# Routing squares added on GpSimd, and two decay spans computed as small tiles on TensorE

## Chip, cores and metric

The kernel runs on one core of a Trainium2 chip. The metric is device time in microseconds (us) for one execution; the median of three runs is the number that a change is judged by.

## What is computed

Two small decoder models run one after the other on 256 tokens of width 1024 (272 with 16 meta tokens in the first model), in float32.

The first model has two layers. Layer 0 mixes with a short convolution, layer 1 with latent attention, and both end in a two-level mixture of experts. The part that the change touches is the routing ahead of the experts:

```python
h = h + hier_moe(rmsnorm(h, norm_ffn_g[i]), w_grp[i], w_exp[i], ...)
y = xf * lax.rsqrt(jnp.mean(xf * xf, axis=-1, keepdims=True) + NORM_EPS) * g
g_logits = xf @ w_grp ; e_logits = xf @ w_exp      # 8 groups, 8 experts in each
```

So each token needs the sum of the squares of its 1024 channels and 72 logits before its two experts are known.

The second model has two layers, each with a gated linear recurrence (8 heads of 128) beside a sparse attention. In the recurrence the weight between a query t and an earlier key s is a product over channels with a decay in it:

```python
attn = jnp.einsum('bhtk,bhsk,bhtsk->bhts', q_, k_, jnp.exp(b_t - b_s))   # s <= t
```

The kernel computes that triangle by halves. For a span n, keys in the first half of each block of n tokens meet queries in its second half; both are scaled by the decay to the middle of the block, and a plain product of the two gives the weights. Spans 8, 64, 32, 16, 128 and 256 together cover the triangle.

## The kernel before

Every engine has one instruction stream written out by hand, and counting semaphores order them. TensorE's stream is `conv`, `moe(0)`, `mla`, `moe(1)`, two norm sums, `layer2(0)`, `layer2(1)`, and the other engines have functions of the same names. Weights come in units of 1 MB (two loads of 512 KB each, `load_dense`, L427) through a ring of three slots; SyncE (SP) issues a load as soon as TensorE has done with the slot. ScalarE (ACT) copies a unit's rounded upper part (`upper`, L1240), VectorE (DVE) subtracts it to get the rest (`lower_units`, L1691), and TensorE then runs three products for each tile (`mm3`, L565 to L567).

**Routing.** `residual` (L653) makes the eight channel chunks of the mixer's output projection, 24 products each. After each chunk DVE adds it to the hidden state `hT` (L745, recorded at L1711), multiplies it by the norm's gain (L746) and signals `x_gain`; ACT squares it into `mo_squares` (L1287, recorded at L1223) and signals `nrm_sq`. One chunk later TensorE runs `logits(layer, k)` (L613) for it: three products of 72 columns into the logits (L622), and then three of a single column that add the chunk's squares over its 128 channels (L627). All go into one bank of PSUM. The logits of chunks 0 and 1 both come after chunk 2. After chunk 7 TensorE runs `logits` for chunks 6 and 7, closes the sum with a product with zeros (L630) and signals `lg_done`; ACT takes the root, DVE picks the experts.

GpSimd (POOL) has little to do there. Its stream (L1660 to L1671) is `split_chunks` for the mixer's output, which ends before chunk 0 is made, then `split_unit` of a unit that comes after the experts.

**Experts.** In `moe`, 16 quads of four experts go through TensorE, 12 MB each. `load_experts` (L466) loads the first quad and parts of the second during the routing; later loads wait until TensorE has used the place (`used`, L482).

**Recurrence.** In `layer2` TensorE alternates between projection units (`JOBS`, L87) and the products of one span (L1062 to L1077): 16 products for a span below 256, each 128 keys by 128 queries with 128 channels, in two parts of four heads with one signal each (`lv_mm`). DVE makes the scaled keys and queries (`decay`, L2053, and L2147 to L2156; signal `lv_kq`). For spans 64, 32, 128 and 256 ACT copies only the block's part, keys of a first half and queries of a second half, out of PSUM (`gather`, L1494 to L1509); for 8 and 16 DVE does so with a mask (L2089). All 16 products of a span below 256 are full squares, whatever part of them is read. The jobs with span 128 also hold a first product of the compressed attention (`c1`, L1023), already run as four column tiles of 30 output channels side by side.

Of the kernel before, what the change touches and what calls it, by code (L numbers as in the profile page):

```python
# [16 lines left out]
ALU = mybir.AluOpType  # L17
# [3 lines left out]
P = 128  # L21
D = 1024
DC = D // P
META = 16
SEQ = 256
T = META + SEQ
TT = 3
# [10 lines left out]
SLOT = 32  # L38
ROUNDS = -(-T // SLOT)
QU = 12  # L40
QP = QU // 2
TWICE = PAIRS_OF_SLOTS
MLA_SCALE = 192.0 ** -0.5
# [4 lines left out]
CHUNK = 64  # L48
# [52 lines left out]
SPANS = (NEAR, 64, 32, 16, P, SEQ)  # L101
# [99 lines left out]
def build(nc, h_in, consts_in, vecs_in, dense, experts, out):  # L201
    with ExitStack() as ctx:
# [32 lines left out]
        psum = ctx.enter_context(nc.psum_tensor("banks", [P, 8, 512], F32))  # L235
        flat = psum[:, :, :].rearrange("p b n -> p (b n)")

        def C(name):
            a, n = CONST_AT[name]
            return consts[:, a:a + n]  # L240
# [36 lines left out]
        def upper_of(slot):  # L277
# [4 lines left out]
        nrm_sq, nrm_sum, nrm_root, nrm_out = (sem(n) for n in ("nrm_sq", "nrm_sum", "nrm_root", "nrm_out"))  # L282
# [10 lines left out]
        b2 = {n: sem(f"b2_{n}") for n in (  # L293
            "lb_d lb_e pj_done pj_copied ng_done gate_ready sig_done lin_ready ln_done lv_d lv_e lv_kq lv_mm lv_at "
            "av_done o_copied osq osum olog oroot o_h rope_done kp_ready crope_done cs_ready ce_done c1_exp c1_ready z_ready "
            "sc_done mx_ready e_done p_ready pt_done pta_copied ptb_copied pv_done o_n "
            "wo_done wo_copied x_new n_new oh_hi oh_lo on_hi on_pool at_zero g_hi").split()}
# [37 lines left out]
        mo_squares = arena[:, a.at - DC * T:a.at].rearrange("p (c t) -> p c t", c=DC)  # L335
        mo_xs, mo_st, mo_stw, mo_sw = a(DC, P), a(TT, 4, SLOT), a(TT, 4, SLOT), a(TP)
# [42 lines left out]
        b_g, b_k, b_b, b_ke, b_qe = (a(HEADS, SEQ) for _ in range(5))  # L379
# [176 lines left out]
        def _(pe):  # L556
            t = Turns(pe)
            n_unit, n_tile, n_split = 0, 0, 0

            def mm(o, lhsT, rhs, k, n):  # L560
                return pe.matmul(o, lhsT, rhs, start=(k == 0), stop=(k == n - 1))  # L561
# [51 lines left out]
            def logits(layer, k):  # L613


                if k == 0:
                    pe.wait_ge(moe_sem[layer]["sw_ready"], 1)
                    mm(psum[:, 0, 0:TT * 73], C("ident"), mo_sw[:, 0:TT * 73], 0, 2)
                wr = V(f"wr{layer}").rearrange("p (k n) -> p k n", k=8)
                t.next(route["x_gain"])  # L620
                for i in range(TT):
                    pe.matmul(psum[:, 0, i * 72:i * 72 + 72], mo_n[:, k, i * P:i * P + P], wr[:, k, :],  # L622
                              start=False, stop=False)
                t.next(nrm_sq)
                for i in range(TT):
                    n = min(P, T - i * P)
                    m = pe.matmul(psum[0:n, 0, TT * 72 + i:TT * 72 + i + 1], mo_squares[:, k, i * P:i * P + n], C("ones")[:, 0:1],  # L627
                                  start=False, stop=False)
                if k == 7:
                    m = mm(psum[:, 0, 0:TT * 73], C("ident"), mo_sw[:, 0:TT * 73], 1, 2)  # L630
                return m

            def first_two(src, banks):

# [317 lines left out]
            def layer2(layer):  # L952
# [91 lines left out]
                for k in range(8):  # L1044
                    m = mm3(psum[0:24, 4, 0:SEQ], both(wng, k, every), both(b_ns, k, every), k, 8)
# [4 lines left out]
                for i in range(2):  # L1050
                    m = pe.transpose(psum[:, 5, i * 24:i * 24 + 24], gate_rows[:, i * P:i * P + P], C("ident")[0:24, 0:24])
# [4 lines left out]
                for job in range(len(JOBS)):  # L1056
                    for m in ON_PE[job]:
                        make(*m)
                    if job == len(SPANS):
                        break  # L1060

                    for part in range(2):  # L1062
                        heads = range(4 * part, 4 * part + 4)
                        if job:
                            pe.wait_ge(b2["lv_at"], 2 * len(SPANS) * layer + 2 * job - (part == 0))
                        if SPANS[job] == SEQ and part == 0:
                            pe.wait_ge(b2["pj_copied"], n_tile - 3)
                            keep_clock((n_tile - first_tile) % 4, 1)
                        t.next(b2["lv_kq"])
                        for h in heads:  # L1070
                            if SPANS[job] == SEQ:
                                m = mm(flat[:, 2048 + h * P:2048 + h * P + P], b_ke[:, h, 0:P], b_qe[:, h, P:SEQ], 0, 1)
                                continue
                            for i in range(2):
                                at = 2048 + (2 * h + i) * P
                                m = mm(flat[:, at:at + P], b_ke[:, h, i * P:i * P + P], b_qe[:, h, i * P:i * P + P], 0, 1)
                        m.then_inc(b2["lv_mm"], 1)  # L1077

                def scores(h):
# [29 lines left out]
                for h in range(HEADS):  # L1109
                    v = [b_v[:, h // 2, i, (h % 2) * P:(h % 2) * P + P] for i in range(2)]  # L1110
                    at = 2048 + h * SEQ
                    mm(flat[:, at:at + P], v[0], b_at[:, 2 * h, :], 0, 1)
                    mm(flat[:, at + P:at + SEQ], v[0], b_ax[:, h, :], 0, 2)
                    m = mm(flat[:, at + P:at + SEQ], v[1], b_at[:, 2 * h + 1, :], 1, 2)
# [4 lines left out]
                for i in (2, 3, 0, 1):  # L1119
                    m = mm(psum[:, 4 + i, :], C("ones"), b_d[:, i * 512:i * 512 + 512], 0, 1)  # L1120
# [32 lines left out]
                for h in range(HEADS):  # L1153
                    g, n = h // 4, HEADS * layer + h
# [5 lines left out]
                    for br in range(2):  # L1160
# [4 lines left out]
                        m = pe.transpose(psum[0:NCMP, b, 3 * P:4 * P], n_cs[:, br, h * NCMP:h * NCMP + NCMP], C("ident"))  # L1165
# [40 lines left out]
            for c in range(DC):  # L1206
                t.next(nrm_sq)
                m = mm(psum[:, 2, 0:SEQ], g_squares[:, c, :], squares[:, c, 0:SEQ], c, DC)
# [403 lines left out]
        @block.gpsimd  # L1612
        def _(gp):
            t = Turns(gp)

            def lower(lo, whole, hi):

                return gp.tensor_tensor(lo, whole, hi, ALU.subtract)  # L1618

            def split_unit(n):  # L1620

                slot = PLAN[n][0]
                for half, at in enumerate(unit_halves):
                    gp.wait_ge(w_hi, 2 * n + half + 1)
                    lower(ring_parts[:, whole_of(slot), at], ring[:, whole_of(slot), at], ring_parts[:, upper_of(slot), at])\
                        .then_inc(w_ready, 1)

            def layer2(layer):
                if layer:
                    gp.wait_ge(b2["ng_done"], 2 * layer)  # L1630
                else:
                    t.next(b2["n_new"], DC)
                gates, hi = V(f"wng{layer}"), wng_hi[:, :]
                gp.tensor_copy(hi, gates).then_inc(b2["g_hi"], 1)
                t.next(b2["g_hi"])
                lower(V(f"wng{layer}", vecs_parts), gates, hi).then_inc(b2["g_hi"], 1)
                t.next(b2["g_hi"])
                if layer:
                    gp.wait_ge(b2["av_done"], layer)
                gp.memset(wide(b_at), 0.0).then_inc(b2["at_zero"], 1)  # L1640
                for h in range(HEADS):
                    if h in HGRN_AT:
                        t.next(b2["oh_hi"])
                        at = slice(2 * HGRN_AT[h], 2 * HGRN_AT[h] + 2)
                        lower(b_ohs[1][:, at, :], b_p[:, F_HZ + at.start:F_HZ + at.stop, :], b_ohs[0][:, at, :])\
                            .then_inc(b2["oh_lo"], 1)
                    t.next(b2["on_hi"])
                    lower(b_ons[1][:, h, :], b_p[:, F_NZ + h, :], b_ons[0][:, h, :]).then_inc(b2["on_pool"], 1)
                t.next(b2["on_pool"], HEADS)
                for c in range(1, DC - 1):  # L1650
                    gp.wait_ge(b2["wo_copied"], DC * layer + c + 1)
                    gp.tensor_tensor(b_qe[:, 0, :], b_qe[:, 0, :], b_qe[:, c, :], ALU.add).then_inc(b2["on_pool"], 1)
                    t.next(b2["on_pool"])

            def split_chunks(parts, whole, chunks, done=None):
                for c in chunks:
                    t.next(done or x_hi)
                    lower(parts[1][:, c, :], whole[:, c, :], parts[0][:, c, :]).then_inc(x_lo, 1)

            t.next(const_in, 32)  # L1660
            t.next(late_in, 48)
            for n, x in small.items():
                at = SMALL_AT.get(n, (0,))[0]
                gp.tensor_copy(x[:, :], whole_small[:, at:at + P] if n in SMALL else C(n)).then_inc(small_set, 1)
            t.next(x_hi, DC)
            split_chunks(cv_ys, cv_yt, range(DC))
            split_unit(CONV_UNITS)
            split_chunks(ml_os, ml_o, range(HEADS), ml["o_ready"])
            split_unit(FIRST_2)
            layer2(0)  # L1670
            layer2(1)  # L1671
# [726 lines left out]
```

## Time and profile before

| | |
|---|---|
| time, median of 3 runs (lowest, highest) | 1809.59 us (1806.28, 1810.71) |
| time of the profiled execution | 1804.95 us |
| its span in the profile | 1803.2 us |
| TensorE busy, VectorE, ScalarE, GpSimd | 90%, 46%, 35%, 4% |
| data moved | 527.5 MB, mean 293 GB/s |

A float32 product leaves two records of a matmul (and of a weight load) in the trace, so a count of 32 in a row is 16 products. A matmul's duration holds its way through the array; the next one can start before it ends, so the time that a run of them takes is read from start to start.

### The profile page before, as it was taken

What the parts mean: (1) busy time and instruction counts of PE and PEld (TensorE: products, weight loads), DVE (VectorE), ACT (ScalarE), POOL (GpSimd) and SP (SyncE); (2) the same over time, 40 slices, a digit from 0 to 9 for tenths busy, and PEclk for the clock granted to TensorE, in tenths of its full rate; (3) what the DMA queues carried; (4) which work ended last, traced back from release to release, by engine and by line L of the source; (5) the groups of instructions that cost most, each with busy time, mean ns of one, the idle gap of its engine ahead of it and who ended that gap; (6) DMA issues with size and microseconds to landing.
All of it is one profiled execution on the core that took longest, in us unless ns stands there. A gap on an engine that the chain in (4) does not pass through costs nothing.

```text
span 1803.2 us, 30057 instructions
## 1 busy us (share of the span) xinstructions
PE 1620.8 (90%) x12258; PEld 1212.1 (67%) x12258; DVE 822.8 (46%) x1495; ACT 638.7 (35%) x1159; POOL 68.9 (4%) x70
## 2 busy tenths in 40 slices
PE   8999878787879989988878787999999999999997
PEld 8985434343435878543434343599998989999897
DVE  5752121212124754222121212388866656886664
ACT  4431111111112653111010111266557646655763
POOL 0100000000001010000000000100001110000111
PEclk9999999989999999999998999999999999999999
DMA  7878999999999535999999999945542344454232
GB/s 265 315 269 362 427 429 429 427 429 428 428 429 424 200 117 210 386 427 430 427 428 430 427 429 429 379 141 164 186 142 94 115 143 141 164 185 144 94 109 103
DMA packets 62011, 527.50 MB, mean 293 GB/s; under 512 B 7009, under 2 KB 7265, under 8 KB 36833
## 3 DMA queue, kind: packets, MB, share of 16 engines
q1 hardware_dynamic: 61920, 526.22, 73.2%
q8 instruction: 66, 1.08, 0.2%
q14 instruction: 25, 0.20, 0.0%
HBM read 525.15 MB, written 1.05 MB: 292 GB/s over the span
## 4 chain that ended last, share of the span: by engine, by line
PE 56%; DMA 36%; DVE 6%; ACT 1%; issue 1%; SPq 0%; DVEq 0%
DMA ring<-experts 35%; PE banks L561 11%; PE banks L565 11%; PE banks L567 10%; PE banks L566 10%; PE banks L766 7%; PE banks L743 2%; PE banks L784 2%; DVE arena L1711 1%; DVE ring_parts L1691 1%; DMA ring<-dense 1%; PE banks L622 1%; DVE hT L1836 1%; PE banks L627 0%; PE banks L1023 0%
## 5 line engine op out<-in xcount | busy, mean ns | idle before, releaser
L565 PE MATMUL banks<-arena_parts,ring_parts 128*128 128x256 f32 (+1 forms) x1444 | 416.5, 288 | 8.8 <-ACT arena L1236 4.4
L567 PE MATMUL banks<-arena_parts,ring_parts 128*128 128x256 f32 (+1 forms) x1444 | 409.1, 283 | 0.0
L566 PE MATMUL banks<-arena_parts,ring_parts 128*128 128x256 f32 (+1 forms) x1444 | 408.7, 283 | 0.0
L561 PEld LDWEIGHTS banks<-arena 128*128 128x128 f32 (+1 forms) x2416 | 309.7, 199 | 52.8 <-issue 40.9
L561 PE MATMUL banks<-arena 128*128 128x128 f32 (+5 forms) x2416 | 341.1, 296 | 1.2 <-ACT arena L1236 0.7
L766 PE MATMUL banks<-ring,arena 128*32 128x512 f32 x1536 | 205.9, 663 | 114.0 <-DMA ring<-experts 114.0
L1691 DVE TENSOR_TENSOR ring_parts<-ring,ring_parts 128x1024 fp32r<-128x1024 f32 x204 | 244.3, 1231 | 98.8 <-ACT ring_parts L1236 86.5
L565 PEld LDWEIGHTS banks<-arena_parts,ring_parts 128*128 128x128 f32 x1444 | 272.8, 189 | 18.9 <-issue 7.3
L1236 ACT ACTIVATE ring_parts<-ring 128x1024 fp32r<-128x1024 f32 x208 | 215.3, 1055 | 174.8 <-DMA ring<-dense 172.9
L566 PEld LDWEIGHTS banks<-arena_parts,ring_parts 128*128 128x128 f32 x1444 | 273.1, 189 | 0.1
L567 PEld LDWEIGHTS banks<-arena_parts,ring_parts 128*128 128x128 f32 x1444 | 272.6, 189 | 0.0
L1236 ACT ACTIVATE arena<-banks 128x256 f32<-128x256 f32 (+10 forms) x394 | 161.9, 447 | 262.9 <-PE banks L777 160.7
L1880 DVE TENSOR_TENSOR arena<-arena,banks 128x256 f32<-128x256 f32 x32 | 13.5, 421 | 497.8 <-ACT arena L1313 497.8
L1313 ACT ACTIVATE arena<-banks 128x256 f32<-128x256 f32 x32 | 12.3, 383 | 547.9 <-PE banks L766 547.9
L766 PEld LDWEIGHTS banks<-ring,arena 128*32 128x32 f32 x1536 | 43.7, 114 | 238.1 <-DMA ring<-experts 160.2
L743 PE MATMUL banks<-arena 128*128 128x272 f32 x544 | 159.5, 417 | 32.2 <-DVE hT L1836 27.6
L743 PEld LDWEIGHTS banks<-arena 128*128 128x128 f32 x544 | 87.2, 188 | 110.8 <-DVE hT L1836 76.0
L1836 DVE TENSOR_TENSOR hT<-hT,banks 128x272 f32<-128x272 f32 x272 | 115.9, 436 | 40.4 <-PE banks L743 38.1
L784 PE MATMUL banks<-arena 128*32 128x512 f32 x1024 | 116.5, 595 | 0.0
L1887 DVE COPY arena<-banks 128x512 f32<-128x512 f32 x32 | 22.1, 691 | 111.7 <-PE banks L784 111.7
L784 PEld LDWEIGHTS banks<-arena 128*32 128x32 f32 x1024 | 30.0, 109 | 62.8 <-issue 62.8
L1618 POOL TENSOR_TENSOR arena_parts<-arena,arena_parts 128x272 fp32r<-128x272 f32 (+2 forms) x40 | 41.1, 1030 | 677.4 <-ACT arena_parts L1236 583.4
(229 smaller groups left out, 1502.0 us busy)
## 6 DMA issues: line engine op xcount, KB each, us to landing
ring<-experts SPq DMA_DIRECT2D x96, 2048.0 KB, 24.4
arena<-experts SPq DMA_DIRECT2D x79, 2048.0 KB, 23.0
ring<-dense SPq DMA_DIRECT2D x224, 512.0 KB, 4.9
consts_x<-experts SPq DMA_DIRECT2D x16, 2048.0 KB, 25.3
arena<-experts SPq DMA_DIRECT2D x2, 1024.0 KB, 8.5
consts_x<-consts_in SPq DMA_DIRECT2D x2, 1024.0 KB, 16.2
vecs<-vecs_in SPq DMA_DIRECT2D x1, 1125.5 KB, 12.7
hT<-h_in SPq DMA_DIRECT2D x2, 544.0 KB, 4.5
```

The source lines that it names most:

```text
L561: return pe.matmul(o, lhsT, rhs, start=(k == 0), stop=(k == n - 1))
L565: pe.matmul(o, lhsT[0], rhs[0], start=(k == 0), stop=False)
L566: pe.matmul(o, lhsT[0], rhs[1], start=False, stop=False)
L567: return pe.matmul(o, lhsT[1], rhs[0], start=False, stop=(k == n - 1))
L743: pe.matmul(psum[:, banks[c % len(banks)], 0:T], mo_y[:, c * P:c * P + P], mo_sw[:, 0:T], start=True, stop=True).then_inc(s["cmb_done"], 1)
L766: m = pe.matmul(psum[32 * e:32 * e + 32, 3, :], mo_xs[:, k, 32 * e:32 * e + 32], w[:, e, :], start=(k == 0), stop=(k == 7), tile_position= ...
L784: m = pe.matmul(psum[32 * e:32 * e + 32, 4 + half_, :], mo_ht[:, k, 32 * e:32 * e + 32], w[:, e, :], start=(k == 0), stop=(k == 1), tile_p ...
L1236: return act.activation(o, i, ACT.Copy)
L1618: return gp.tensor_tensor(lo, whole, hi, ALU.subtract)
L1691: v.tensor_tensor(ring_parts[:, whole_of(slot), at], ring[:, whole_of(slot), at], ring_parts[:, upper_of(slot), at], ALU.subtract).then_in ...
L1836: v.tensor_tensor(hT[:, c, :], hT[:, c, :], psum[:, banks[c % len(banks)], 0:T], ALU.add).then_inc(s["add_done"], 1)
L1887: v.tensor_copy(mo_y[:, 512:1024], psum[:, 5, :]).then_inc(s["yd_ready"], 1)
```

## The change

In routing, TensorE keeps the 72-column products where they are but no longer runs the one-column products after each chunk. GpSimd gets a new function `sum_squares`: it adds the squares of chunks 1 to 6, one after the other, onto chunk 0's, each add waiting for ACT's square of its chunk. After the logits of chunk 7 TensorE waits for the six adds and runs three one-column products on the sum, then waits for ACT's last square and runs three on chunk 7. In `layer2`, spans 64 and 128 are computed as tiles of only the keys and queries that are read: for span 128 one product of 64 keys by 64 queries for each half and head (16), for span 64 two of 32 by 32 (32), at column positions 0 and 64 of the array.

```diff
+SQUARES_DONE = (8, 3 * 8 + 2 + 3)
@@ logits(layer, k)
-                t.next(nrm_sq)
-                for i in range(TT):
-                    n = min(P, T - i * P)
-                    m = pe.matmul(psum[0:n, 0, TT * 72 + i:TT * 72 + i + 1], mo_squares[:, k, i * P:i * P + n], C("ones")[:, 0:1],
+                if k < 7:
+                    return
+                for c, sem, count in ((0, b2["on_pool"], DC - 2), (DC - 1, nrm_sq, DC)):
+                    t.next(sem, count)
+                    for i in range(TT):
+                        n = min(P, T - i * P)
+                        pe.matmul(psum[0:n, 0, TT * 72 + i:TT * 72 + i + 1], mo_squares[:, c, i * P:i * P + n], C("ones")[:, 0:1],
                                   start=False, stop=False)
-                if k == 7:
-                    m = mm(psum[:, 0, 0:TT * 73], C("ident"), mo_sw[:, 0:TT * 73], 1, 2)
-                return m
+                return mm(psum[:, 0, 0:TT * 73], C("ident"), mo_sw[:, 0:TT * 73], 1, 2)
@@ layer2, products of a span
+                            n = SPANS[job]
                             for i in range(2):
                                 at = 2048 + (2 * h + i) * P
-                                m = mm(flat[:, at:at + P], b_ke[:, h, i * P:i * P + P], b_qe[:, h, i * P:i * P + P], 0, 1)
+                                if n < CHUNK:
+                                    m = mm(flat[:, at:at + P], b_ke[:, h, i * P:i * P + P], b_qe[:, h, i * P:i * P + P], 0, 1)
+                                    continue
+                                for first in range(0, P, n):
+                                    keys, queries = slice(first, first + n // 2), slice(first + n // 2, first + n)
+                                    m = pe.matmul(flat[keys, at + queries.start:at + queries.stop],
+                                                  b_ke[:, h, i * P + keys.start:i * P + keys.stop],
+                                                  b_qe[:, h, i * P + queries.start:i * P + queries.stop],
+                                                  start=True, stop=True, tile_position=(0, first))
@@ GpSimd
+            def sum_squares(layer):
+                for c in range(1, DC - 1):
+                    gp.wait_ge(nrm_sq, SQUARES_DONE[layer] + c + 1)
+                    gp.tensor_tensor(mo_squares[:, 0, :], mo_squares[:, 0, :], mo_squares[:, c, :], ALU.add).then_inc(b2["on_pool"], 1)
+                    t.next(b2["on_pool"])
             split_chunks(cv_ys, cv_yt, range(DC))
+            sum_squares(0)
             split_unit(CONV_UNITS)
             split_chunks(ml_os, ml_o, range(HEADS), ml["o_ready"])
+            sum_squares(1)
             split_unit(FIRST_2)
```

## Rows read from the trace of the kernel before

**Rows 1.** Page, the chain that ended last, by engine.

```profile
PE 56%; DMA 36%; DVE 6%; ACT 1%; issue 1%; SPq 0%; DVEq 0%
```

**Rows 2.** Windows: length, busy us of each engine, granted clock, DMA share, GB/s.

```profile
98.00:126.00 28.00, 28.00 (x235) 27.66 (x234) 11.37 (x22) 5.53 (x11) 0.00 (x0) 1.00 0.59 207
188.00:540.00 352.00, 282.38 (x1991) 145.30 (x1984) 71.69 (x156) 44.79 (x72) 0.00 (x0) 0.95 1.01 428
1220.00:1323.00 103.00, 103.00 (x962) 101.19 (x960) 86.57 (x113) 60.50 (x103) 0.00 (x0) 1.00 0.53 177
```

**Rows 3.** Windows of 4 us at the start of the expert stream, both layers.

```profile
138.00:142.00 4.00, 4.00 (x37) 2.13 (x40) 1.12 (x2) 1.88 (x2) 0.00 (x0) 1.00 0.01 2
...
726.00:730.00 4.00, 4.00 (x39) 1.46 (x37) 1.12 (x2) 1.88 (x2) 0.00 (x0) 1.00 0.28 61
```

**Rows 4.** Timeline, layer 0, the last squares and logits: start, us, engine.

```profile
118.67 0.43 ACT L1223 ACTIVATE arena<-hT 128x272 f32<-128x272 f32 x1 [3.92 <-DVE hT L1711]
122.97 0.68 PE L627 MATMUL banks<-consts_x,arena 128*128 128x1 f32 x6
123.03 0.36 DVE L1746 TENSOR_SCALAR arena<-hT,vecs 128x272 f32<-128x272 f32 x1
123.58 0.89 PE L622 MATMUL banks<-vecs,arena 128*128 128x72 f32 x6
124.31 0.68 PE L627 MATMUL banks<-consts_x,arena 128*128 128x1 f32 x6
124.92 0.64 PE L561 MATMUL banks<-arena,consts_x 128*128 128x219 f32 x2
```

**Rows 5.** Groups by form, GpSimd: count, busy us, mean ns, idle before.

```profile
L1652 POOL TENSOR_TENSOR arena<-arena 128x256 f32<-128x256 f32 x12 | 10.1, 844 | 51.8 <-ACT arena L1236 51.5
```

**Rows 6.** Timeline, layer 0: DVE beside GpSimd, and chunk 2's gain.

```profile
93.63 1.35 POOL L1618 TENSOR_TENSOR arena_parts<-arena,arena_parts 128x272 fp32r<-128x272 f32 x1 [2.25 <-ACT arena_parts L1236]
94.26 1.80 DVE L1691 TENSOR_TENSOR ring_parts<-ring,ring_parts 128x1024 fp32r<-128x1024 f32 x1
...
99.18 2.35 DVE L1691 TENSOR_TENSOR ring_parts<-ring,ring_parts 128x1024 fp32r<-128x1024 f32 x2
102.95 0.36 DVE L1746 TENSOR_SCALAR arena<-hT,vecs 128x272 f32<-128x272 f32 x1
104.95 0.78 PE L622 MATMUL banks<-vecs,arena 128*128 128x72 f32 x6
```

**Rows 7.** Timeline around span 64 (first three rows) and span 128 of layer 0.

```profile
1254.91 3.73 PE L561 MATMUL banks<-arena 128*128 128x128 f32 x32
1258.40 0.36 PE L565 MATMUL banks<-arena_parts,ring_parts 128*128 128x256 f32 x1
1258.85 2.36 DVE L1691 TENSOR_TENSOR ring_parts<-ring,ring_parts 128x1024 fp32r<-128x1024 f32 x2 [4.37 <-PE banks L561]
...
1302.77 1.08 PE L1023 MATMUL banks<-ring,arena 128*30 128x128 f32 x32
1303.78 3.84 PE L561 MATMUL banks<-arena 128*128 128x128 f32 x32
1307.37 0.36 PE L565 MATMUL banks<-arena_parts,ring_parts 128*128 128x256 f32 x1
```

**Rows 8.** Durations of the narrow tiles of L1023 (ns, least, median, most).

```profile
L1023 PEld LDWEIGHTS banks<-ring,arena x256: 103/108/108, 1270.0 to 1635.3; 128*30 128x30 f32 x128
L1023 PE MATMUL banks<-ring,arena x256: 272/273/296, 1270.0 to 1635.4; 128*30 128x128 f32 x128
```

**Rows 9.** Timeline: the unit after span 128, its lower part on DVE and its first product.

```profile
1310.91 2.36 DVE L1691 TENSOR_TENSOR ring_parts<-ring,ring_parts 128x1024 fp32r<-128x1024 f32 x2
1313.09 0.28 PE L565 MATMUL banks<-ring_parts,arena_parts 128*128 128x256 f32 x1
...
1626.93 2.36 DVE L1691 TENSOR_TENSOR ring_parts<-ring,ring_parts 128x1024 fp32r<-128x1024 f32 x2
1628.77 0.28 PE L565 MATMUL banks<-ring_parts,arena_parts 128*128 128x256 f32 x1
```

## Prediction

> **What bounds the kernel now.** I read the chain that ended last first, then windows by stage, then timelines of the places that the diff touches. The chain is TensorE for 56% and expert loads for 36% [rows 1], and the windows say where each rules. In the stretch ahead of the first routing TensorE is busy for all 28 us while the loads run at a share of 0.59; from 188 to 540 us the loads are full (1.01, 428 GB/s) and TensorE waits; while the spans of the recurrence are computed TensorE is busy for all 103 us again [rows 2]. All edits are in stretches of the first and third kind, where a product less is time less, as long as nobody else was just as late.
>
> The expert stream could swallow what routing gains: its bytes are fixed. But before it begins the DMA engines stand idle, share 0.01 from 138 to 142 us in layer 0 and 0.28 from 726 to 730 us in layer 1 [rows 3], since the next load waits for TensorE to free the first place. A routing that ends earlier starts the stream earlier, and all that follows it.
>
> **Routing: removed.** The three one-column products of a chunk cost 0.61 us, from 122.97 to the next logits at 123.58 [rows 4]. They go for chunks 0 to 5, in a stretch where TensorE never waits: 6 x 0.61 = 3.66 us. Chunk 6's go too, but next are chunk 7's logits, and these need its gain, which DVE ends at 123.03 + 0.36 = 123.39 [rows 4]. With a signal's way they start at about 123.55 instead of 123.58: 0.03 us. Before, the removed products just covered that wait.
>
> **Routing: added.** At the end three products on the sum stand ahead of those on chunk 7: 0.61 us (124.31 to 124.92) [rows 4], all on the path. GpSimd's six adds: a 128x256 add of the same kind took 844 ns on average [rows 5], at 272 columns 0.9 us; a subtraction of 272 columns took 1.35 us at worst [rows 6]. They come one for each chunk, 4.35 us apart before and 3.7 us after. The last one waits for chunk 6's square, which ends at 118.67 + 0.43 = 119.10; its result is wanted 5 us later, when the logits of chunk 7 are through at 124.31 [rows 4]. The adds cost TensorE nothing, and would only if GpSimd were 3 us late at the end. Nothing of GpSimd's is queued behind them that is due before the experts end. No DMA is moved: the loads that wait for a chunk come earlier with it.
>
> **A wait that becomes near.** GpSimd's first add falls beside DVE's lower part of a unit, 99.18 to 101.53, ahead of chunk 2's gain, which ends at 103.31. Its logits start at 104.95, after the change at about 104.95 - 2 x 0.61 = 103.73: 0.42 us of slack are left [rows 6]. When GpSimd ran for 1.35 us beside such an operation, DVE took 1.80 us for what takes 1.18 (half of 2.35) [rows 6], so 0.6 us late, a wait of 0.2 us; in layer 1 I take 0.1. Routing: 3.66 + 0.03 - 0.61 = 3.1 us for each of two layers, less 0.3: **5.9 us**.
>
> The Trainium skill (SBUF — State Buffer, "SBUF: two separate sides") says that a DVE operation with two SBUF inputs and a GpSimd operation that reads SBUF lock each other out for a whole instruction. By it DVE would be late by a whole add of 0.9 us, and the wait 0.5 us: routing 5.4 us or so. The rows show a delay of under half of GpSimd's time, and I keep to them.
>
> **Spans 64 and 128: what goes.** Sixteen full squares take 1258.40 - 1254.91 = 3.49 us for span 64 and 1307.37 - 1303.78 = 3.59 us for span 128 [rows 7], 0.11 us for each of 32 records.
>
> **What comes.** The trace has no 32- or 64-wide tile with so few columns. The nearest row is the compressed attention's: 30-wide tiles, 128 columns, 32 records on four tiles side by side in 1303.78 - 1302.77 = 1.01 us [rows 7], so eight rounds of 0.126 us. Span 64: 64 records on two tiles are 32 rounds of 32 columns. Scaled by columns a round is 0.032 us, 1.0 us in all; if the two tiles do not run side by side, 2.0 us; if a round costs as much as one of 128 columns, 4.0 us. Span 128: 32 records of 64 columns on one tile, half of 0.11 us each, 1.8 us; at worst 0.126 each, 4.0. To this I add 0.4 us for going into the narrow tiles and out again at span 64, by the row that is nearest: the squares behind the narrow tiles take about 0.1 us longer than behind full ones, and loads ahead of them aren't covered. At span 128, which has such a change already, 0.1. I take 1.4 + 0.4 and 1.8 + 0.1: 1.7 us less at each span.
>
> **What of it stays.** At span 64 DVE is idle for 4.37 us until TensorE's second part is done [rows 7], so DVE moves with TensorE, and so do the loads, which are issued as TensorE frees places: 1.7 us pass on. Span 128 is tighter. The unit after next begins at 1313.09, and DVE ends the first half of its lower part about 1310.91 + 1.18 = 1312.09: 1.0 us of slack, 0.66 in layer 1 (1628.77 against 1628.11) [rows 9]. DVE is busy without a break from 1302 on, so it does not move with span 128. With a signal's way of 0.06 us the gain is cut to 0.9 and 0.6 us. Later steps (ACT's exponentials, the loads, the heads) are set off by TensorE and follow. Recurrence: 2 x 1.7 + 0.9 + 0.6 = **4.9 us**.
>
> **The sum.** 5.9 + 4.9 = 10.8 us off the profiled execution's 1804.95 us. That execution lies 4.6 us under the median of the three runs, 1809.59, and I take the same 10.8 from the median: 1798.8 us. Bounds: routing 5.0 to 6.3, recurrence 0 (all rounds dear: 4.0 + 0.4 is even more than 3.49) to 6.4 (1.0 us at span 64).
>
> **Rivals.**
> - *The small products give nothing.* A fixed cost per record takes back what the columns save: 32 rounds at 0.11 us. For it: no row has so few columns in narrow tiles. Against it: rounds of 0.126 us carry four records. Only routing is left: 1809.6 - 5.9 = 1803.7 us.
> - *The stream swallows routing.* The loads end no earlier. For it: the stage is bound by them. Against it: the idle stretch ahead of the stream [rows 3]. 1809.6 - 4.9 = 1804.7 us.
> - *Slower: narrow tiles do not hide their loads.* If in spans 64 and 128 each load waits for the matmul before it and the matmul for its load, a round costs a load of 0.108 us and a matmul of 0.272 [rows 8], less the columns that are missing (three quarters and half of 0.109): 0.30 and 0.33 us. That is 9.6 and 10.4 us for the two spans in place of 3.49 and 3.59, 12.9 us a layer, 25.8 in both, and with routing's 5.9 back 1829.5 us. It decides from a round of about 0.157 us on, where the spans lose routing's 2.95 us a layer. Against it: rounds of 0.126 us are shorter than load and matmul together. The Trainium skill (TensorE: Matmul & The Clock Gate, "What overlaps and what doesn't") says that a weight load overlaps a running matmul only where the row group differs, and all these tiles use the same rows; by that rule this rival would hold. The rounds of rows 7 and 8 contradict it.
> - *It doesn't do what it says.* If GpSimd's chain were late, the wait on it takes the place of the products; with six adds of 1.35 us that start only at 119.1, TensorE would wait until 127.2 instead of 124.3, and routing gains nothing. Against it: five of the adds have their inputs 4 us and more earlier.
>
> **How the numbers follow.** From no change a measurement can tell 0.3%, 5.4 us here. Both parts as forecast: 0.64. Small products worth nothing: 0.14, and at 5.9 us it falls on both sides of the bound, mostly the faster one. Stream or GpSimd swallow routing: 0.10, the same. Loads not hidden: 0.05, slower. The rest, 0.07, is a wait that I do not see: the same. Faster 0.64 + 0.11 = 0.75, same 0.20, slower 0.05. The range has at its low end 12.7 us (6.3 + 6.4) and 2 us of spread of a median, 1794.5, and at its high end the case without routing, 1804.7 to 1805.
>
> **What would show it.** Routing: `lg_done` about 3 us earlier from chunk 0 on in both layers, three products on the sum without idle time ahead of them, GpSimd's last add over 2 us earlier; the expert stream starts as much earlier. Recurrence: span 64 at about 1.8 us, span 128 at 1.9, and an idle time of TensorE for DVE ahead of the unit after next, 0.7 to 1.1 us. The prediction is wrong if spans take over 3 us, if TensorE waits for GpSimd, or if the first expert load after the routing does not move.

## The result and the profile after

| | before | after |
|---|---|---|
| median of 4 runs (lowest, highest) | 1810.15 us (1806.28, 1812.97) | 1792.97 us (1792.04, 1794.28) |
| time of the profiled execution, span | 1804.95, 1803.2 us | 1794.28, 1792.5 us |

The ratio is 0.991, with a 95% interval of 0.989 to 0.993. Forecast were 1798.8 us and a range from 1794.5 us: the change gave more than the range allowed, by 1.5 us. One execution, in experiment 11, took 3131.79 us, and no trace here shows why; the ratio there leaves it out.

**Routing.** The timeline of the changed kernel in layer 0 (start, duration, engine, line; in brackets the idle time before an instruction and what ended it), from GpSimd's first add to the end of the logits; the third row is the second of the two DVE operations of the first, by itself:

```profile
99.47 2.94 DVE L1711 TENSOR_TENSOR ring_parts<-ring,ring_parts 128x1024 fp32r<-128x1024 f32 x2
99.69 1.63 POOL L1670 TENSOR_TENSOR arena<-arena 128x272 f32<-128x272 f32 x1 [4.43 <-ACT arena L1234]
...
100.60 1.80 DVE L1711 TENSOR_TENSOR ring_parts<-ring,ring_parts 128x1024 fp32r<-128x1024 f32 x1
...
103.82 0.36 DVE L1766 TENSOR_SCALAR arena<-hT,vecs 128x272 f32<-128x272 f32 x1
104.23 0.30 PEld L623 LDWEIGHTS banks<-vecs,arena 128*128 128x128 f32 x2 [0.30 <-DVE arena L1766]
...
116.60 0.76 POOL L1670 TENSOR_TENSOR arena<-arena 128x272 f32<-128x272 f32 x1 [2.90 <-ACT arena L1234]
119.02 0.78 PE L623 MATMUL banks<-vecs,arena 128*128 128x72 f32 x6
120.11 0.89 PE L623 MATMUL banks<-vecs,arena 128*128 128x72 f32 x6 [0.31 <-DVE arena L1766]
120.83 1.35 PE L631 MATMUL banks<-consts_x,arena 128*128 128x1 f32 x12
122.11 0.64 PE L562 MATMUL banks<-arena,consts_x 128*128 128x219 f32 x2
```

The six products on the sum and on chunk 7 (12 records) start at 120.83, right behind the logits that start at 120.11. GpSimd's last add had ended at 117.36, 3.5 us earlier: nobody waits for it. From the first logits to the close of the sum at 122.11 it is 22.47 us (from 99.64), where it was 25.65 (99.27 to 124.92, [rows 4]). At 104.23 TensorE waits 0.30 us for the gain of chunk 2, which is the near wait of the prediction: DVE's lower part beside the first add took 2.94 us in place of 2.35 [rows 6].

Behind the close the trace shows something that the edit did not ask for. From 122.76 to 126.17 TensorE's granted clock is 0.50, which is 1.2 GHz in place of 2.4 (a window in it: length, busy us of each engine, granted clock, DMA share, GB/s):

```profile
122.80:126.00 3.20, 3.20 (x17) 3.20 (x16) 2.38 (x10) 1.89 (x4) 0.00 (x0) 0.50 0.97 415
```

Ahead of it TensorE had run the 12 one-column records, the close and the first transposes of the tokens. In this window transposes start 0.21 us apart in place of 0.11, and the first expert product comes 14.79 us behind the close, where it is 14.53 in the kernel before and in experiment 3. The second trace of the changed kernel has the same dip; experiments 3, 8 and 11, with the same routing code, do not have it, so the edit alone does not bring it.

**Spans.** The same view at span 64 (first three rows) and at span 128 with the unit after next, layer 0:

```profile
1251.47 1.21 PE L1084 MATMUL banks<-arena 128*32 128x32 f32 x64
1252.61 0.39 PE L566 MATMUL banks<-arena_parts,ring_parts 128*128 128x256 f32 x1
1252.89 2.36 DVE L1711 TENSOR_TENSOR ring_parts<-ring,ring_parts 128x1024 fp32r<-128x1024 f32 x2 [2.55 <-PE banks L1084]
...
1296.87 1.08 PE L1025 MATMUL banks<-ring,arena 128*30 128x128 f32 x32
1297.88 2.08 PE L1084 MATMUL banks<-arena 128*64 128x64 f32 x32
1299.88 0.38 PE L566 MATMUL banks<-arena_parts,ring_parts 128*128 128x256 f32 x1
...
1305.22 2.36 DVE L1711 TENSOR_TENSOR ring_parts<-ring,ring_parts 128x1024 fp32r<-128x1024 f32 x2
1306.51 0.39 PE L566 MATMUL banks<-ring_parts,arena_parts 128*128 128x256 f32 x1 [0.73 <-DVE ring_parts L1711]
```

Read from start to start, span 64 takes 1.14 us (1251.47 to 1252.61) where it took 3.49 [rows 7], and span 128 2.00 us where it took 3.59. At 1306.51 stands the new idle time of TensorE for DVE that was forecast, ahead of the unit after next.

**The chain** of the changed kernel, by engine:

```profile
PE 52%; DMA 38%; DVE 8%; ACT 1%; issue 1%; SPq 0%; DVEq 0%
```

TensorE's share falls from 56% [rows 1], and those of the loads and of DVE rise by 2 points each. On the two pages the experts' loads stay at 35%, and those of the dense weights go from 1% to 2%: what is left outside the experts hangs more on weights and lower parts. The windows at the start of the expert stream (length, busy us by engine, granted clock, DMA share, GB/s), 2.55 us earlier in layer 0 and 4.26 in layer 1, by which the first expert product is earlier:

```profile
135.45:139.45 4.00, 4.00 (x37) 2.14 (x40) 1.12 (x2) 1.88 (x2) 0.00 (x0) 1.00 0.03 6
721.74:725.74 4.00, 4.00 (x39) 1.46 (x37) 1.12 (x2) 1.88 (x2) 0.00 (x0) 1.00 0.10 25
```

As in [rows 3], the loads are all but idle in them: the stream starts as much earlier as the routing ends.

**Stage by stage.** Starts of TensorE's products in the traces, taken as differences (us); "again" is the same kernel in a second series, the first two experiments below:

| stage | before | before again | after | after again |
|---|---|---|---|---|
| start to first logits | 99.27 | 99.61 | 99.64 | 98.83 |
| routing 0: first logits to first expert product | 40.18 | 40.19 | 37.26 | 37.34 |
| experts 0 | 435.74 | 437.46 | 437.20 | 438.31 |
| routing 1 | 40.17 | 40.17 | 36.84 | 36.84 |
| experts 1 | 435.67 | 435.65 | 435.68 | 435.49 |
| end of experts 1 to first compressed product (span 64) | 107.66 | 108.33 | 106.00 | 105.87 |
| third to fourth compressed product (span 128) | 16.16 | 16.59 | 15.58 | 15.47 |
| end of layer 0's heads to first compressed product (span 64) | 167.96 | 168.11 | 165.93 | 165.97 |
| third to fourth compressed product (span 128) | 16.16 | 16.16 | 15.22 | 15.24 |

The experts of layer 0, which nothing touches, take anything from 435.5 to 438.3 us in the 14 traces of this study, in no clear order by edit. Before's profiled execution is among the short ones, after's is 1.46 us longer. Between these two the stages with edits are 11.5 us shorter and the others together 0.8 us longer, so that the 10.67 us between the two executions lie near the forecast 10.8 by chance.

### The profile page after: what moved, and what is told of

Read it like the earlier page. It is cut to its first block, busy times and chain, and to the rows that moved or that the text cites. A ratio compares the mean times of both kernels' runs of the same rounds, so it can differ in the third digit from the quotient of the medians.

```text
span 1792.5 us, 30065 instructions
## 1 busy us (share of the span) xinstructions
PE 1606.0 (90%) x12250; PEld 1197.1 (67%) x12250; DVE 824.1 (46%) x1495; ACT 639.4 (36%) x1159; POOL 81.6 (5%) x82
## 4 chain that ended last, share of the span: by engine, by line
PE 52%; DMA 38%; DVE 8%; ACT 1%; issue 1%; SPq 0%; DVEq 0%
DMA ring<-experts 35%; PE banks L562 10%; PE banks L566 10%; PE banks L568 9%; PE banks L567 9%; PE banks L768 7%; DMA ring<-dense 2%; PE banks L745 2%; PE banks L786 2%; DVE ring_parts L1711 1%; DVE arena L1731 1%; DVE hT L1856 1%; PE banks L623 0%; DVE arena L1737 0%; ACT ring_parts L1247 0%
## 5 line engine op out<-in xcount | busy, mean ns | idle before, releaser
L562 PEld LDWEIGHTS banks<-arena 128*128 128x128 f32 x2288 | 293.5, 198 | 52.2 <-issue 39.2
L562 PE MATMUL banks<-arena 128*128 128x128 f32 (+4 forms) x2288 | 324.4, 296 | 1.2 <-ACT arena L1247 0.5
L745 PEld LDWEIGHTS banks<-arena 128*128 128x128 f32 x544 | 87.3, 188 | 110.7 <-DVE hT L1856 75.9
```

The lines of the kernel that those rows point to most:

```text
L745: pe.matmul(psum[:, banks[c % len(banks)], 0:T], mo_y[:, c * P:c * P + P], mo_sw[:, 0:T], start=True, stop=True).then_inc(s["cmb_done"], 1)
```

## Experiments

Each kernel was timed in five rounds beside before's on the same chip; rows and stages are of its profile. Diffs show the line that matters.

**1 and 2. Both kernels again**, no edit.

> The kernel before, unchanged. It shows how far two sets of runs of one kernel lie apart on one chip. Theory A (the edits are worth the 10.8 us that their terms give, as the two profiled executions say, and the 17 us between the medians hold some 6 us of spread between executions of the kernel before): ratio 1.000 within 0.002, and single runs spread over 4 us or more. Theory B (the edits are worth 17 us in an execution without a profile): ratio 1.000, single runs within 2 us.

> The changed kernel, unchanged, on the same chip as the run before. Theory A: 10 to 12 us under the kernel before (ratio 0.9934 to 0.9945). Theory B: 16 to 18 us under it (ratio 0.990 to 0.991).

Before again 1807.98 us against 1808.56, ratio 0.9994 (0.9984 to 1.0004), single executions from 1804.60 to 1810.01: the spread that Theory A has. After again 1794.0 us, ratio 0.992 (0.9903 to 0.9936): 14.6 us less, the interval reaching from 11.6 to 17.5. That lies between the two theories. The stages with edits in the table sum to 12.4 us: routing 2.9 + 3.33; span 64 2.3 in each layer, by the means of the six traces at its old cost and of the six in which narrow tiles are all that differs there (108.14 to 105.84, 168.14 to 165.81); span 128 0.75 + 0.85, from 16.16 to 15.41 and 15.31, the means of four traces (the two above, experiments 4 and 6). So the edits were worth more than the 10.8 us forecast, by the interval and by the stages. The interval does not exclude 17 us, but the stages show no more than 12.4.

**3. Routing alone** (the diff's parts in `logits` and GpSimd, full squares for the spans).

> Only the routing part of the change. Theory A: 5.5 to 6.5 us under the kernel before, with the first logits product of each expert layer's end moved by 2.6 and 3.3 us as in the changed kernel. Theory B, with the missing 6 us in the routing: 11 to 12 us under it; with them in the spans: 6 us.

1799.19 us, 9.4 less, ratio 0.9952 (0.9936 to 0.9968). The routings took 36.95 and 36.85 us, 6.5 less than before: by the stages Theory A. The 9.4 lie between the theories, and the rest of them within the interval (5.8 to 11.6 us).

**4. Spans alone** (the diff's part in `layer2`).

> Only the spans part. Theory A: 4.5 to 5.5 us under the kernel before; span 64 at 1.14 us in place of 3.5 and span 128 at about 2, as in the changed kernel. Theory B with the missing 6 us in the spans: 10 to 11 us under it.

1800.86 us, 7.7 less, ratio 0.9953 (0.9936 to 0.9969). Both halves add up to 17.1 us where the whole gave 14.6; the intervals, 2.9 us to either side, cover that. The stages of span 64 took 105.84 and 165.91 us, those of span 128 15.32 and 15.45, as in the whole: some 6.1 us by the stages, more than Theory A's 4.5 to 5.5 and far from Theory B's 10.

**5. Span 64 alone**, the diff's part in `layer2` in before's kernel with its condition changed.

```diff
-                                if n < CHUNK:
+                                if n != CHUNK:
```

> Before's kernel with span 64 alone as small tiles. Theory A (the size of span 64 was set too low): the 64 records take 1.14 us, as in the profile of the changed kernel, in place of 3.49 us, and all of that passes on, since DVE waited over 4 us there: 2.35 us in each layer, 4.7 us by the stage (from the last product of the experts, or the heads of the layer before, to the next compressed product), 4.7 us off the median, give or take 2 us of spread. Theory B (the prediction's sizes hold and the rest of the surplus is spread of the expert loads): 1.7 us in each layer, 3.4 us by the stage.

1801.71 us against 1806.95, 5.2 less, ratio 0.9968 (0.9958 to 0.9979). The stages took 105.84 and 165.64 us: 2.3 and 2.5 less than in the traces with full squares, 4.8 in all. Theory A holds: all of span 64's 2.35 us passes on, 0.65 us a layer more than forecast.

**6. Span 128 alone** (`n != P` in the same place).

> Before's kernel with span 128 alone as small tiles. The products take 2.0 us in place of 3.6, as in the changed kernel. Theory A (DVE's lower part of the unit after next caps the gain): the stage behind it is shorter by 0.6 to 1.0 us in each layer, with an idle time of TensorE for DVE of 0.5 to 1.0 us, 1.2 to 2.0 us off the median. Theory B (no cap; DVE follows): 1.6 us in each layer, 3.2 us off the median.

1805.93 us, ratio 0.9994 (0.9985 to 1.0003): by the timing alone nothing clear, and at most 2.7 us. The trace shows 15.29 and 15.33 us between the compressed products where there were 16.16, 1.7 us in all of the 3.2 that TensorE saves there. The row behind, the unit after next:

```profile
1311.63 0.39 PE L565 MATMUL banks<-ring_parts,arena_parts 128*128 128x256 f32 x1 [0.43 <-DVE ring_parts L1700]
```

Theory A: DVE caps it, as the prediction had it (0.9 and 0.6); the idle time is a little shorter than either expected.

**7. Fewer columns without narrow tiles.** Every product of spans 64 and 128 keeps its 128 keys and loses half of its queries.

```diff
+                                ...
+                                o, q = (x.rearrange("p (k t) -> p k t", t=n)[:, :, n // 2:]
+                                        for x in (flat[:, at:at + P], b_qe[:, h, i * P:i * P + P]))
+                                m = mm(o, b_ke[:, h, i * P:i * P + P], q, 0, 1)
```

> Before's kernel, spans 64 and 128 with all 128 keys of a block, but only the queries that are read: 32 records of 64 columns each over the whole array, none in narrow tiles. Theory A (the columns set the time of a record down to this width, at the 0.0625 us that the 64-column records of the changed kernel show): 2.0 us for either span, so 1.5 us less at span 64 in each layer and for span 128 what the narrow tiles give, 0.6 to 1.0; 4 to 5 us off the median. Theory B (a full-width weight load is not covered by 64 columns, only a narrow one is): a record stays at 0.11 us and the two spans at 3.5 us; no gain, 0 us.

1808.07 us, ratio 1.0003 (0.9993 to 1.0013). Theory B. The timeline at span 64 and span 128:

```profile
1258.36 3.68 PE L561 MATMUL banks<-arena 128*128 128x64 f32 x32
1261.85 0.36 PE L565 MATMUL banks<-arena_parts,ring_parts 128*128 128x256 f32 x1
...
1307.03 3.79 PE L561 MATMUL banks<-arena 128*128 128x64 f32 x32
1310.62 0.36 PE L565 MATMUL banks<-arena_parts,ring_parts 128*128 128x256 f32 x1
```

32 records of 64 columns take 3.49 and 3.59 us, just what 32 of 128 columns took [rows 7]. Each record has a load of 128 keys, and goes on taking 0.11 us; with 64 keys and the same 64 columns (span 128 of the changed kernel) it takes 2.00 / 32 = 0.0625 us. So fewer queries alone gain nothing: fewer keys are needed. By the nearest row fewer keys alone would not be enough either: the 30-wide tiles with all 128 columns take 0.126 us a round [rows 7], which for the 32 rounds of span 64 makes 4.0 us, an estimate. The changed kernel has fewer of both; no run has span 64 or 128 with fewer keys alone.

**8. Span 32 in small tiles too**, 128 records of 16 columns on four tiles.

```diff
-                                if n < CHUNK:
+                                if n < SLOT:
```

> The changed kernel with span 32 as small tiles too: 128 records of 16 columns on four tiles side by side, in place of 32 records in 3.67 us. Theory A (a record costs its place in the queue, 0.018 us as at span 64, whatever its columns): 128 x 0.018 = 2.3 us, 1.4 us less in each layer. Theory B (a round of tiles costs its columns): 32 rounds of 16 columns, 0.6 us, 3.1 us less in each layer. Theory C (a record of a narrow tile has a floor near 0.035 us, which at span 64 two tiles shared): 128 x 0.035 = 4.5 us, 0.8 us more in each layer. If the stage behind span 32 passes it on: 2.8, 6 or -1.6 us against the changed kernel, whose median on the chip before was 14.6 us under the kernel before.

1790.84 us against 1806.95, ratio 0.9914 (0.99 to 0.9928): no clear gain over the changed kernel. Yet the products are cheaper than any theory but B had it. The groups by shape from 1250 to 1300 us (busy us, mean ns of one):

```profile
L1084 PEld LDWEIGHTS banks<-arena 128*64 128x64 f32 x32 | 1.9, 138 | 0.2 <-issue 0.2
L1084 PEld LDWEIGHTS banks<-arena 128*16 128x16 f32 x128 | 1.3, 94 | 0.0
L1084 PEld LDWEIGHTS banks<-arena 128*32 128x32 f32 x64 | 1.1, 113 | 0.1
```

And TensorE's timeline in layer 0, with the first row of the same idle time in layer 1:

```profile
1265.88 1.30 PE L1084 MATMUL banks<-arena 128*16 128x16 f32 x128
1267.11 0.39 PE L566 MATMUL banks<-arena_parts,ring_parts 128*128 128x256 f32 x1
...
1270.21 0.28 PE L567 MATMUL banks<-arena_parts,ring_parts 128*128 128x256 f32 x1
1272.10 0.28 PE L568 MATMUL banks<-arena_parts,ring_parts 128*128 128x256 f32 x1 [1.61 <-issue]
...
1583.33 0.28 PE L567 MATMUL banks<-arena_parts,ring_parts 128*128 128x256 f32 x1 [2.43 <-issue]
```

128 records in 1.23 us, where 32 full ones took 3.59 in the trace of before; then, in the middle of a tile's 24 products, an idle time of 1.6 us (2.4 in layer 1) for which the profile has no releaser ("issue"). The stage to the next compressed product is 0.65 us shorter in layer 0 and 1.6 us longer in layer 1. In layer 1 the granted clock is 0.50 (1.2 GHz) from 1584.1 to 1587.5, behind the idle time, and products start 0.21 us apart in place of 0.12. The burst gives 2.4 us there, the idle time takes 2.6 and the clock some 1.5, which comes near the 1.6:

```profile
1584.13:1587.50 3.37, 3.37 (x18) 3.37 (x17) 2.51 (x4) 3.29 (x8) 0.00 (x0) 0.50 0.06 22
```

The transfers of the window from 1269.5 to 1271 us (queue: packets, MB, share of 16 engines) have one packet of the queue of instructions, the only one between 1259 and 1273 us:

```profile
q8 instruction: 1, 0.02, 4.0%
```

Such a packet of 16,384 bytes comes for about every 250 of TensorE's products and loads in the trace. I take what it brings for a page of 256 instructions. The burst and its loads are 256 instructions in 1.2 us. The idle times stand some 52 and 38 instructions behind it, at the end of a page by this reading. That page then held 204 instructions of the burst (1.0 us) and 52 x 0.06 = 3.1 us of full products, or in layer 1 218 (1.0 us) and 2.3 us. The idle time between starts beyond the usual 0.12 is 1.8 and 2.6 us. Both sums are 5.9 us: an estimate of how long the next page takes from when it is asked for.

**9. GpSimd's first add later** (FIRST_ADD is 3).

```diff
-                    gp.wait_ge(nrm_sq, SQUARES_DONE[layer] + c + 1)
+                    gp.wait_ge(nrm_sq, SQUARES_DONE[layer] + max(c, FIRST_ADD) + 1)
```

> The changed kernel with GpSimd's first add waiting for the square of chunk 3, so that no add runs beside DVE's lower part of a unit ahead of chunk 2's gain. Theory A (GpSimd beside DVE made DVE late, and that costs the wait of TensorE ahead of chunk 2's logits): layer 0's routing, from the first logits to the first expert product, is 0.3 to 0.5 us shorter than in the changed kernel, layer 1's by at most 0.1; the lower part beside it takes 2.4 us again in place of 2.94. Theory B (the lower part was late for another reason): no difference, within 0.05 us in either layer. The median moves by less than can be told, 0.5 us.

1793.56 us, ratio 0.9922 (0.9909 to 0.9935). The lower part and chunk 2's logits in layer 0:

```profile
98.75 2.35 DVE L1712 TENSOR_TENSOR ring_parts<-ring,ring_parts 128x1024 fp32r<-128x1024 f32 x2
...
102.51 0.36 DVE L1767 TENSOR_SCALAR arena<-hT,vecs 128x272 f32<-128x272 f32 x1
...
103.32 0.78 PE L624 MATMUL banks<-vecs,arena 128*128 128x72 f32 x6
```

2.35 us again, and no wait. Routing took 36.64 and 36.58 us, 0.6 and 0.26 less than in the changed kernel. In layer 0 some 0.3 of that is the dip of the clock, which this trace does not have: against experiments 3, 8 and 11, without it too, it is 0.3. Theory A for layer 0; in layer 1 the delay had cost 0.16 us more than I had expected.

**10. GpSimd's adds alone**, into a place that nothing reads, beside before's products; TensorE waits for them ahead of the close.

```diff
+                    gp.tensor_tensor(root[:, 0:T], mo_squares[:, 0, :], mo_squares[:, c, :], ALU.add).then_inc(b2["on_pool"], 1)
```

> Before's kernel with GpSimd's six adds put beside it, into a place that nothing reads, while TensorE still sums all eight chunks: what GpSimd's work costs by itself. Theory A (hidden, but for a DVE operation that it delays, and before's removed products still cover that): the routing of either layer within 0.05 us of before's, the lower part beside the first add 2.9 us long; the median as before. Theory B (the delay reaches TensorE): layer 0's routing 0.2 to 0.5 us longer.

1807.91 us, ratio 1.0003 (0.9994 to 1.0013), routings of 40.17 and 40.15 us.

```profile
98.99 2.93 DVE L1702 TENSOR_TENSOR ring_parts<-ring,ring_parts 128x1024 fp32r<-128x1024 f32 x2
```

Theory A: the lower part takes 2.93 us and nobody feels it, since the products that the change removes still cover it. The delay costs only with the removal.

**11. Span 32 in small tiles, TensorE's later instructions moved by 200** (SHIFT is 400 waits, two to an instruction; with the edit of experiment 8).

```diff
+                for _ in range(SHIFT if layer else 0):
+                    pe.wait_ge(const_in, 16)
                 pe.wait_ge(route["route_ready"], layer + 1)
```

> The kernel with span 32 as small tiles too, and 200 instructions that only wait for what is long there, put where TensorE is idle for some 10 us behind the routing of layer 1, so that every later instruction of TensorE stands 200 further on. Theory A (the idle times of 1.9 and 2.7 us behind span 32, that nothing in the profile released, are fetches of instructions: a page of 256 is used up in some 4 us there, and the next is there only about 6 us after it was asked for; moved, the burst is shared by two pages): both idle times vanish, and span 32 gives 2.2 us or more in each layer against the changed kernel, 4 to 5 us off the stage and off the median of the changed kernel. Theory B (a dense load or something else that is bound to the burst): idle times of the same size at the same place of the work, and no more than 0.6 us in all.

1808.48 us, ratio 1.0005 (0.9996 to 1.0013). The waits cost far more than the idle time that they were put into: routing 1 took 54.35 us, 17.5 more. But both idle times behind span 32 are gone. The trace in layer 0 goes from the last records of the burst into the next unit, and no idle time over 0.25 us follows up to the next compressed product:

```profile
1286.12 0.40 PE L1087 MATMUL banks<-arena 128*16 128x16 f32 x25
1286.44 0.39 PE L567 MATMUL banks<-arena_parts,ring_parts 128*128 128x256 f32 x1
1286.67 0.28 PE L568 MATMUL banks<-arena_parts,ring_parts 128*128 128x256 f32 x1
```

The stages took 14.05 and 14.23 us in place of 16.17. The burst is the same, the loads of weights are the same, only the ends of the pages lie elsewhere: Theory A, on the idle times. On the median the waits hide what that is worth. Smaller idle times without a releaser came at other places, 0.60 us at 1239.32 and 0.68 us at 1549.71.

**12. Span 32, the later add, and the move by other means** (SHIFT is 51 products, 204 instructions; with the edits of experiments 8 and 9).

```diff
-                keep_clock(7, 3)
+                keep_clock(7, 1 if layer else 3)
+                for _ in range(SHIFT if layer else 0):
+                    mm(psum[0:16, 7, 0:16], C("ones")[:, 0:16], consts[:, 0:16], 0, 1)
```

> The changed kernel with three more edits: span 32 as small tiles, the first add of GpSimd behind chunk 3, and the later instructions of TensorE put some 200 further on, this time by 51 products of 16 columns behind the routing of layer 1, with two of the three idle products there (0.9 us each) left out in exchange. Theory A (fetches of instructions, as in the run before, and the waits put there were what cost 17 us): no idle time behind span 32, 2.0 us less in each layer between the compressed products on either side of it; routing of layer 0 0.6 us and of layer 1 0.25 us shorter than in the changed kernel; nothing lost at the 51 products; 4 to 5 us under the changed kernel, which stood 14 us under the kernel before: a ratio of about 0.990. Theory B (the burst costs something wherever it stands, or the 51 products delay the routing): no better than 0.992.

1787.87 us (1787.29 to 1789.49) against 1806.21, ratio 0.9896 (0.988 to 0.9913): Theory A, and the lowest median here; its span is 1787.7 us, that of the changed kernel 1792.1 to 1793.1 with or without the later add. Routing took 36.65 and 36.59 us, the stages of span 32 13.91 and 14.03. One idle time of 0.44 us without a releaser is left, at 1218.20.

## Why the prediction was right and wrong

**Two terms failed: the size of span 64, and the base with its spread.** The first made the sum 10.8 us where the stages show 12.4; the second put the time outside the range.

**Span 64.** The scaling by columns of the nearest row gave 1.0 us, and the trace has 1.14. I took 1.4, between that and two dearer readings, and 0.4 more for going into narrow tiles and out again, of which 0.1 shows (the first record starts 0.20 us behind the unit's last, where it was 0.12). So 1.7 us a layer became 2.35, and since DVE moved with it, as argued, 3.4 became 4.6 us.

**The scale.** For the narrow tiles scaling by columns was right: in the changed kernel the rounds of span 64 start 0.031 us apart, where it gave 0.032. For span 128 I scaled a full record, "half of 0.11 us each" (1.8 us forecast, 2.00 measured), and there the reason was wrong: experiment 7 has the half of the columns and no gain. The load has to shrink with them. The Trainium skill (TensorE: Matmul & The Clock Gate, "LDWEIGHTS (loading the stationary operand)") has the time of a load go with the columns of the stationary operand alone, here the keys. The loads' means of 192, 138, 113 and 94 ns for 128, 64, 32 and 16 keys do fall with the keys, though by less than in proportion, and in experiment 7 half the queries leave them at 192. In this kernel keys and queries shrank together, so the wrong scale gave nearly the right number.

**Routing came out right within 0.3 us, by two errors that cancel**: 2.9 + 3.33 for 5.9. Experiment 9, without the delay ahead of chunk 2, has 3.54 and 3.59 us where I had 3.1 for a layer. From one chunk's logits to the next it is 3.67 us after and was 4.35, so a chunk gave 0.68 and not 0.61: the logits and the products behind them are each 0.04 us shorter too. Against that the delay cost more than forecast. The wait ahead of chunk 2 came, 0.30 us in layer 0 for 0.2, and in layer 1 the delay cost 0.26 us, by experiment 9, for 0.1; the dip of the clock took some 0.3 more in layer 0, which nothing in the prediction provides for.

DVE was late by 0.59 us, as the row of before had it (0.6). The lock told of by the Trainium skill (SBUF — State Buffer, "SBUF: two separate sides") agrees in kind: the two take turns. DVE's first operation keeps its 1.22 us, the add takes 1.63 us where undisturbed ones take 0.76, and DVE's second operation takes 1.80. In size the delay is less than the whole add, 0.76 as measured and 0.9 as I had it. GpSimd's chain was in time by 3.5 us. That the stream took nothing back is shown for its start; the experts of both layers took 872.5 us on average in the seven traces with before's routing and 873.9 in the seven with the new one (871.0 to 876.6 in all), so that 1 us or so taken back is not excluded.

**Span 128 was right in sum**: 1.6 us for 1.5, capped by DVE, though by layer 0.75 for 0.9 and 0.85 for 0.6.

**The rivals.** Loads that are not hidden would have needed rounds of over 0.157 us; a round of two records of span 64 takes 1.14 / 32 = 0.036. The Trainium skill's rule that I set beside that rival (TensorE: Matmul & The Clock Gate, "What overlaps and what doesn't") does not hold for these tiles, which share their rows; what the Trainium skill (TensorEngine Tiling (Array Packing), "Key Properties") says of tiles, that different ones load and multiply in parallel, agrees with these 0.036 us.

**The base and the range.** With the sizes as measured the sum is 6.2 + 4.6 + 1.6 = 12.4 us. From 1809.59 us that is 1797.2, still above 1792.97. The base is the other part: before's median of three runs stood high, since four longer series gave 1806.2 to 1808.6 us (71 runs). From 1807.3, the median of all these, 12.4 us less is 1794.9. What is then left, 1 to 2 us against the two medians of the changed kernel (1794.0 and 1792.97), lies within the interval of experiment 2 (11.6 to 17.5 us); whether more than spread stands behind it is not settled. The range failed by its floor: it took the best case of both terms and 2 us of spread (which makes 1794.9, not the 1794.5 that stands there), but the base alone was a median of runs 4.4 us apart.

## What to carry over

Cut both sides of a small product: 64 columns over 128 loaded keys cost what 128 columns cost, 30-wide tiles with all 128 columns take 0.126 us a round, and 32 by 32 tiles that lie side by side cost a third of the full squares. After such a cut ask what was hidden behind the removed work: here a DVE delay, DVE's lower part two units on, and the fetch of TensorE's own instructions. A sum that comes out right can hold two wrong terms, as routing's did; one run with the disturbance taken away shows it. Take the base of a forecast from as many runs as there are, and give it a spread of its own.

## What was not expected of the hardware

TensorE can run out of instructions. A page of 256 that was used up in 3.3 to 4.1 us, by the estimate of experiment 8, left idle times of 1.6 and 2.4 us, and moving the code by 200 instructions took them away with nothing else changed in the burst. The Trainium skill (Runtime: NRT & Kernel Launch, "Instruction fetch mechanics") tells of blocks of 16 KiB, 256 instructions, that are fetched while the one before runs and whose cost is mostly hidden; the packets here have that size, and the two idle times are a case where it is not hidden. That the fetch takes 5.9 us from its request is worked out from two idle times only. The second surprise is experiment 11's waits: 200 instructions that wait for what is long there took 17.8 us, 0.09 us each, while the 204 instructions of experiment 12's 51 products took 2.7 us at the same place.
